# Hybrid decoder layer: VectorE scales, gates and rounds attention's result a head at a time; 32-row tile first; RG-LRU factor in four places

**Trace summary.** One profiled execution on the slowest core, in us unless ns is written; L12 is line 12 of the kernel. 1 busy time (PEld: TensorE's weight loads), 2 busy tenths in 40 slices (PEclk: granted clock), 3 DMA queues, 4 the chain that ended last, 5 costly groups with the idle time before them and its releaser, 6 DMA issues.

```text
span 818.0 us, 13334 instructions; the slowest of 8 cores (810.8 to 818.0 us)
## 1 busy us (share of the span) xinstructions
PE 746.4 (91%) x4434; PEld 397.1 (49%) x4500; DVE 494.3 (60%) x803; ACT 330.4 (40%) x678; POOL 195.6 (24%) x271
## 2 busy tenths in 40 slices
PE   3776788969898999999999999999999999999996
PEld 1533345434454454444454446666666644444442
DVE  7687889899966588833364665122222236667665
ACT  4769774778639358536435624112212200000000
POOL 4523522453223253221143112111100000111100
PEclk9999898889999999999999999999999999999999
DMA  8996520666388569172447733999944063233211
GB/s 170 167 196 169 139 78 26 168 155 141 82 187 201 99 154 197 61 165 46 104 98 158 171 112 122 190 187 187 188 86 80 1 232 107 103 104 131 78 69 60
DMA packets 49010, 105.66 MB, mean 129 GB/s; under 512 B 7336, under 2 KB 25512, under 8 KB 48432
## 3 DMA queue, kind: packets, MB, share of 16 engines
q0 software_dynamic: 11456, 39.59, 30.1%
q1 hardware_dynamic: 32160, 60.38, 23.7%
q10 hardware_dynamic: 5328, 4.85, 1.8%
HBM read 113.41 MB, written 31.04 MB: 177 GB/s over the span
## 4 chain that ended last, share of the span: by engine, by line
PE 75%; DVE 9%; ACT 7%; issue 5%; DMA 2%; POOL 1%; DVEq 0%; ACTq 0%; SPq 0%; POOLq 0%
PE ps L951 35%; PE ps L1184 18%; PE ps L773 8%; PE ps L821 4%; PE ps L786 4%; PE ps L797 2%; DVE s_bst L1639 1%; DMA s_wgu<-wgu 1%; DVE s_qB L1743 1%; ACT s_hb L1198 1%; PE ps L841 1%; PE ps L979 1%; DMA s_Rr<-xp 1%; PE ps L935 1%; ACT s_A L1370 1%
## 5 line engine op out<-in xcount | busy, mean ns | idle before, releaser
L951 PE MATMUL ps<-s_hT,s_wgu 128*128 128x512 bf16 (+3 forms) x1737 | 314.4, 339 | 6.7 <-DVE s_gst L1878 2.4
L951 PEld LDWEIGHTS ps<-s_hT,s_wgu 128*128 128x128 bf16 x1760 | 172.0, 98 | 139.9 <-issue 10.4
L1184 PE MATMUL ps<-s_wd,s_gT 128*128 128x512 bf16 x688 | 151.1, 379 | 2.2 <-DVE s_gT L1878 1.3
L1456 ACT ACTIVATE s_stmp<-ps 128x512 f32<-128x512 f32 (+3 forms) x110 | 56.6, 515 | 158.5 <-PE ps L951 147.7
L1878 DVE TENSOR_TENSOR s_gT<-s_stmp,ps 128x346 bf16<-128x346 f32 (+3 forms) x73 | 38.8, 532 | 126.1 <-PE ps L951 124.7
L1184 PEld LDWEIGHTS ps<-s_wd,s_gT 128*128 128x128 bf16 x704 | 68.7, 98 | 84.2 <-issue 1.6
L773 PE MATMUL ps<-s_hT,s_win 128*128 128x512 bf16 (+1 forms) x412 | 84.9, 357 | 4.8 <-ACT s_XL L1282 2.3
L637 POOL DMA_DIRECT2D s_wgu<-wgu x50 | 28.3, 565 | 188.4 <-PE ps L951 141.2
L1878 DVE TENSOR_TENSOR s_gst<-s_stmp,ps 128x512 bf16<-128x512 f32 x37 | 25.3, 684 | 78.6 <-ACT s_stmp L1456 36.0
L786 PE MATMUL ps<-s_win,s_hT 128*128 128x512 bf16 x247 | 63.9, 408 | 1.3 <-DVE s_qB L1743 0.5
L773 PEld LDWEIGHTS ps<-s_hT,s_win 128*128 128x128 bf16 x424 | 37.0, 100 | 48.1 <-issue 12.2
(11 more groups left out here) (191 smaller groups left out, 937.5 us busy)
## 6 DMA issues: line engine op xcount, KB each, us to landing
s_wgu<-wgu POOLq DMA_DIRECT2D x50, 512.0 KB, 8.3
s_dres<-h_d SPq DMA_DIRECT2D x16, 512.0 KB, 3.5
y_p<-s_dres SPq DMA_DIRECT2D x32, 256.0 KB, 2.0
s_X<-xp SPq DMA_DIRECT2D x13, 512.0 KB, 4.9
h_d<-s_X SPq DMA_DIRECT2D x13, 512.0 KB, 3.1
h_d<-s_Rr SPq DMA_DIRECT2D x12, 512.0 KB, 5.3
s_wd<-wd POOLq DMA_DIRECT2D x11, 512.0 KB, 14.6
s_Rr<-h_d SPq DMA_DIRECT2D x10, 512.0 KB, 5.4
```

Of the source, the lines that this page charges most:

```text
L951: m = e.matmul(ps[:, b, 0:N], lhsT=wgu[:, x, g, k, :], rhs=hT[:, k, c0:c0 + N], start=(k == 0), stop=(k == 7))
L1184: t = e.matmul(ps[0:P, b, :], lhsT=gT[:, f, c0:c0 + P], rhs=wd[:, f, 512 * half:512 * half + 512], start=(f == 0), stop=(f == NF - 1))
L1456: e.activation(out=stmp[:, 0:N], in_=ps[:, M.bank("gu", f, t, 0), 0:N], func=AF.Silu).then_inc(*up("act_done", "ev", "gu", f, t, 0))
```

**Starting point.**

| | us |
|---|---|
| median of 3 runs | 819.88 (819.54 to 823.86) |
| profiled execution: its own time | 819.57 |
| its span on the slowest core | 818.0 |
| TensorE (PE) busy | 746.4 (91%) |
| VectorE (DVE) busy | 494.3 (60%) |
| ScalarE (ACT) busy | 330.4 (40%) |
| GpSimd (POOL) busy | 195.6 (24%) |

**Reference program.**

```python
def _layer(h, conv_buf, lru_h0, gla_s0, segments, p):
    proj = jnp.einsum('btd,dc->btc', h, w_in)          # h: (B, T, 1024), after an input LayerNorm
    x_lru, g_lru, q, k, v, g_gla, a_lr = split(proj)   # 512, 512, 256, 256, 512, 512, 16
    u, conv_new = _causal_conv(x_lru, conv_buf, conv_w, conv_b)      # width 4
    r = sigmoid(blockdiag(u, ga_w) + ga_b)
    i = sigmoid(blockdiag(u, gx_w) + gx_b)
    a = exp(-LRU_C * r * softplus(-lam))
    xin = sqrt(-expm1(2.0 * log(a))) * (i * u)
    hs[t] = a[t] * hs[t-1] + xin[t]
    y_lru = hs * gelu(g_lru)
    log_a = log_sigmoid(a_lr @ al_w + al_b) / 16
    o, s = _gla_chunks(q * 64**-0.5, k, v, log_a, gla_s0, chunk)     # 4 heads, dk 64, dv 128
    o = o * lax.rsqrt(jnp.mean(o * o, -1, keepdims=True) + RMS_EPS)  # by head
    y_gla = (o * gn_g) * silu(g_gla)
    mix = concat([y_lru, y_gla]) @ w_out
    h = _layer_norm(ALPHA * h + mix, ln1_g, ln1_b)
    return _layer_norm(ALPHA * h + (silu(h @ wg) * (h @ wu)) @ wd, ln2_g, ln2_b), s, hs[-1], conv_new
```

**Change tried.** Attention's result: before, VectorE multiplied the bank by the silu gate into `sgt` (`osg`), and GpSimd multiplied that by the root factor into `ytok`, after it had raised the factor to its power. Now VectorE does both products and the rounding in one operation a head (`ytd`), later in its program; the sum for the factor (`rsum`) stands ahead of the mask. The RG-LRU factor lies in four places, in `gt`, whose former content is used up by then. The 32-row tile goes first, and its projections and evictions go into the start. The samples' states are decayed in two steps ahead of other work; some loads, stores and small copies are moved.

```diff
-    S = tile("S", [128, 2, 544], F32, at=pos[0] - 4352)
-    XO = [1, 2, 3, 4, 0] + list(range(5, 17))
...
 sync_prog
-        spill_h(5)
-        load_x(8)
+        load_S(0, 0)
+        load_S(0, 1)
         w.wait_ge(*at("xls", 3))
         e.dma_start(out=conv_s[:, :, 2, :], in_=xst[:, :, :]).then_inc(*land("st_cx", "cx"))
-        load_S(0, 0)
+        spill_h(5)
+        load_x(8)
...
 pool_prog (the load of wo also moves from here to behind ub(0, 3))
-                            in1=S[:, c % 2, lo(n):544], op=ALU.mult)
+                            in1=gt[:, c, lo(n):544], op=ALU.mult)
         def ytk(g):
             w.wait_ge(*at("ssq", g))
-            if g >= 2:
-                w.wait_ge(*at("ytok", g - 2))
             e.tensor_tensor(out=rms[:, g % 2, :], in0=rms[:, g % 2, :], in1=nhalf[:, 0:1].to_broadcast([128, 4]), op=ALU.pow).then_inc(
                 *up("pool_done", "rms", g))
-            w.wait_ge(*at("rms", g))
-            w.wait_ge(*at("osg", g))
-            if g >= 2:
-                w.wait_ge(*at("mm", "yt", g - 2))
-            e.tensor_tensor(out=ytok[:, g % 2, :].rearrange("p (h v) -> p h v", v=128),
-                            in0=sgt[:, g % 2, :].rearrange("p (h v) -> p h v", v=128),
-                            in1=rms[:, g % 2, :].unsqueeze(2).to_broadcast([128, 4, 128]), op=ALU.mult).then_inc(
-                                *up("pool_done", "ytok", g))
...
-            for c in range(3):
-                hlast(n, c)
...
-            hlast(n, 3)
...
             ytk(4 * n + 2)
+            for c in range(4):
+                hlast(n, c)
...
 pe_prog, start (the old places of the small projections, behind tile 4 and in batch 0, are gone)
-        T(0, 1, bT[0])
+        T(0, 0, bT[0])
+        T(0, 1, bT[1])
         w.wait_ge(*at("ev", "T", 0, 1))
         w.wait_ge(*at("win", 0))
+        lowrank(small, bas, 32, "as")
...
-        T(0, 4, bT[3])
         w.wait_ge(*at("win", 2))
+        bsm = room("sm")
+        for c in range(4):
+            proj(wx[c], 0, 128, small, ps[:, bsm, 32 * c:32 * c + 32], "xls", c)
+        T(0, 4, bT4)
...
 act_prog
-        for t in XO[:4]:
+        for t in range(5):
             cast(0, t)
+            if t == 2:
+                w.wait_ge(*at("mm", "as"))
+                e.activation(out=aT[:, 0:32], in_=ps[:, M.bank("as"), 0:32], func=AF.Copy).then_inc(
+                    *up("act_done", "ev", "as"))
             evT(0, t)
...
+            if t == 3:
+                w.wait_ge(*at("mm", "xls", 3))
+                w.wait_ge(*at("xl0"))
+                for c in range(4):
+                    xs = ps[:, M.bank("sm"), 32 * c:32 * c + 32]
+                    e.activation(out=U[:, c, 0:32], in_=xs, func=AF.Identity, scale=CW(c, 3), bias=CB(c)).then_inc(
+                        *up("act_done", "uts", c))
+                    if c < 2:
+                        e.activation(out=XL[:, c, 3:19], in_=xs[:, 16:32], func=AF.Copy).then_inc(*up("act_done", "xlm", c))
+                    e.activation(out=xst[:, c, :], in_=xs[:, 0:16], func=AF.Copy).then_inc(*up("act_done", "xls", c))
...
         def root(n, c):
-            v = S[:, c % 2, lo(n):544]
+            v = gt[:, c, lo(n):544]
...
             if n == 0:
                 state(0)
+            root(n, 2)
+            root(n, 3)
+            if n == 0:
+                (eviction of vs, from ahead of the roots)
             if nx:
                 cast(0, t_of(n + 1, 1))
             if n >= 1:
                 cast(1, p)
             fill(n, "w1")
-            root(n, 2)
-            root(n, 3)
             for i in range(4):
                 g = 4 * n + i
                 if i >= 1:
                     square(g - 1)
-                if (n, i) == (0, 3):
-                    samp_decay(0, 0)
+                if n == 0 and i >= 2:
+                    samp_decay(0, i - 2)
                 silu(g)
...
-            if n == 0:
-                samp_decay(0, 1)
...
 dve_prog
         stats(0, 0)
         stats(0, 1)
+        fin(0, 0)
         fin(0, 1)
...
-        fin(0, 0)
...
         def a2(n, c):
             w.wait_ge(*at("A", n, c))
-            if n >= 1 or c >= 2:
-                pn, pc = (n, c - 2) if c >= 2 else (n - 1, c + 2)
-                w.wait_ge(*at("X", pn, pc))
-            else:
-                w.wait_ge(*at("us", 3))
+            w.wait_ge(*at("iu", n, c))
             v = A[:, c, lo(n):544]
-            e.scalar_tensor_tensor(out=S[:, c % 2, lo(n):544], in0=v, scalar=0.9999999, in1=v, op0=ALU.min,
+            e.scalar_tensor_tensor(out=gt[:, c, lo(n):544], in0=v, scalar=0.9999999, in1=v, op0=ALU.min,
                                    op1=ALU.mult).then_inc(*up("dve_done", "A2", n, c))
...
         def rsum(g):
             w.wait_ge(*at("osq", g))
-            if g >= 2:
-                w.wait_ge(*at("ytok", g - 2))
...
-        def osg(g):
+        def ytd(g):
             w.wait_ge(*at("sgt", g))
-            w.wait_ge(*at("osq", g))
-            e.tensor_tensor(out=sgt[:, g % 2, :], in0=ps[:, M.bank("o", g), :], in1=sgt[:, g % 2, :], op=ALU.mult).then_inc(
-                *up("dve_done", "osg", g))
-            M.same(("ev", "o", g), ("osg", g))
+            w.wait_ge(*at("rms", g))
+            if g >= 2:
+                w.wait_ge(*at("mm", "yt", g - 2))
+            for h in range(4):
+                hs = slice(128 * h, 128 * h + 128)
+                t = e.scalar_tensor_tensor(out=ytok[:, g % 2, hs], in0=ps[:, M.bank("o", g), hs], scalar=rms[:, g % 2, h:h + 1],
+                                           in1=sgt[:, g % 2, hs], op0=ALU.mult, op1=ALU.mult)
+            t.then_inc(*up("dve_done", "ytok", g))
+            M.same(("ev", "o", g), ("ytok", g))
...
             fill(n, "kt")
-            ktev(n)
             a2(n, 0)
             a2(n, 1)
+            ktev(n)
+            a2(n, 2)
+            a2(n, 3)
...
             for i in range(4):
                 g = 4 * n + i
                 if i >= 1:
                     fill(n, "a%d" % i)
+                    rsum(g - 1)
                     mask(g)
                     statev(g)
-                if i >= 1:
-                    osg(g - 1)
-                    rsum(g - 1)
                 if i == 1:
                     lscan(n, 2)
...
                     if n >= 1:
                         mix(p + 2)
+                    ytd(g - 1)
                     lscan(n, 3)
                     fill(n, "c1")
...
                     if n >= 1:
                         mix(p + 3)
+                if i >= 2:
+                    ytd(g - 1)
+                if i == 3:
                     ytev(g - 2)
-            osg(4 * n + 3)
             rsum(4 * n + 3)
             if nx:
                 fin(0, t_of(n + 1, 3))
+            ytd(4 * n + 3)
             yl(n, 0)
```

More of the change, by code:

```diff
@@ L253, in seq @@
         return 16 if n == 0 else 32
-    XO = [1, 2, 3, 4, 0] + list(range(5, 17))
-    XIX = {t: i for i, t in enumerate(XO)}
     def xslot(t):
@@ L292, in lnix @@
     def lnix(L, t):
-        return (2 if t == 0 else XIX[t] % 2) if L == 0 else 2 + UIX[t] % 2
+        return (2 if t == 0 else (t - 1) % 2) if L == 0 else 2 + UIX[t] % 2
     def lnprev(L, t, k):
         if L == 0:
-            return XO[XIX[t] - k] if t and XIX[t] >= k else None
+            return t - k if t > k else None
         i = UIX[t]
@@ L302, in hbuf @@
     def hbuf(L, t):
-        return hb[:, XIX[t] % 2, :] if L == 0 and t < 5 else hb[:, L, :]
+        return hb[:, t % 2, :] if L == 0 and t < 5 else hb[:, L, :]
     def hbprev(L, t):
         if L == 0:
-            i = XIX[t]
-            return None if i < 2 else (0, XO[i - 2]) if i < 5 else (0, XO[i - 1])
-        return (0, 4) if UIX[t] == 0 else (1, UO[UIX[t] - 1])
+            return None if t < 2 else (0, t - 2) if t < 5 else (0, t - 1)
+        return (0, 3) if UIX[t] == 0 else (1, UO[UIX[t] - 1])
     def xrows(t):
@@ L338, in llast @@
         return max(LOADS[l], key=lambda ft: FIX[ft])
-    LOADAT = {(2, "start"): (0, 1), (2, "u3"): (2,), (2, "r0"): (3,), (2, "r1"): (4, 5), (2, "x1"): (6, 7), (2, "hl"): (8, 9),
+    LOADAT = {(2, "start"): (0, 1), (2, "u3"): (2,), (2, "r0"): (3,), (2, "r1"): (4, 5), (2, "x1"): (6, 7), (2, "hl"): (8,), (2, "y0"): (9,),
               (2, "r2"): (10,), (2, "h3"): (11,), (2, "y1"): (12,), (2, "y3"): (13, 14),
@@ L448, in sync_prog @@
         load_x(7)
+        load_S(0, 0)
+        load_S(0, 1)
+        w.wait_ge(*at("xls", 3))
+        e.dma_start(out=conv_s[:, :, 2, :], in_=xst[:, :, :]).then_inc(*land("st_cx", "cx"))
         spill_h(5)
         load_x(8)
-        w.wait_ge(*at("xls", 3))
-        e.dma_start(out=conv_s[:, :, 2, :], in_=xst[:, :, :]).then_inc(*land("st_cx", "cx"))
-        load_S(0, 0)
         w.wait_ge(*at("vs"))
@@ L458, in sync_prog @@
         load_x(9)
-        load_S(0, 1)
         w.wait_ge(*at("vs_d"))
@@ L598, in pool_prog @@
         for i in range(4):
-            rstd(0, XO[i])
+            rstd(0, 1 + i)
             load_win(2 * i)
```

(66 more changed lines are left out.)

**Estimate beforehand.** The prediction took TensorE as the limit from batch 2 on, with only its waits for other engines ahead of that to be won. Its terms, -3 -3 -1 +1 +2, gave about -4 us: 816.0 us, range 810.5 to 821.0.

**After the run.** New time over old: 1.0418, so slower.

| | before | after |
|---|---|---|
| median, us | 819.88 | 854.79 |
| ratio to before (95% interval) | 1 | 1.0418 (1.0395 to 1.0441) |
| span of the profiled execution, us | 818.0 | 853.2 |

The account below looks back on a forecast made before the run.

Parts of the forecast that it names:

- The bank's late release: Result's bank freed only behind residual addition and statistics; batch 2's filler matmul takes it eight turns later: 2 us lost.
- its worst case: Late bank release and sum ahead of mask stall TensorE 2 us in each of four batches, start gives nothing: 822 us.
- The price of the operations: VectorE's four 128-column products, 0.338 us each, take at most 1.35 us, up to 0.67 us more a group.
- the 1 us that this was to cost in batch 1: VectorE, busy 46.4 of 50 us in batch 1, has four groups at up to 0.67 us more: 1 us lost.
- 3 us from the transposes of the gated result: Batch 0: of 5.8 us in four waits for GpSimd's product, which goes, 3 us counted as won.
- 3 us from the four places of the RG-LRU factor: One transpose's 4.7 us wait for ScalarE, behind roots whose squares waited for GpSimd's multiplication, is removed: 3 us won.
- 1 us from the start, with the 32-row tile first: Start: the tile's evictions leave a stretch where TensorE waited 2.3 us, but its work delays other tiles: 1 us won.

**Why the prediction was wrong.**

The main cause of the measured outcome: the product that frees the result's bank was put behind other work in VectorE's program, and TensorE, which takes the eight banks in turn, waited for it 26.7 us in batches 1 to 3. With the bank freed where the kernel before freed it, by one more VectorE operation a group, and all else of the change left in, the ratio to the kernel before fell from 1.0418 to 1.0131: 0.0287 of 819.88 us, about 23.5 of the 34 us. With nothing added, and two of each four products moved ahead of the statistics and the residual addition (and one of GpSimd's four powers a little earlier), the ratio was 1.0184.

Point by point:

- **The bank's late release was named, and mis-sized: this is the step that failed.** The prediction followed the turns of the banks for one taker, the filler in batch 2, and put 2 us on it; its worst case was 2 us in each of four batches. Measured were 10.0 us in batch 1 (5.58, 2.98 and 1.46), 7.8 us in batch 2 (3.04, 1.60 and 3.11) and 8.8 us in batch 3 (3.12, 4.70 and 0.99). Counting eight banks on from each result gives the taker of each: in batch 1 the next group's result, an output projection and a gate projection; in batch 2 the filler, scores and the filler; in batch 3 the filler, a result and the filler. What VectorE had ahead of the product was also more than a residual addition and its statistics: a scan and another tile's statistics too, 5.6 us for the first group of batch 1, and whole normalizations for the second.
- **Most of the loss came where TensorE had almost no idle time before.** In batch 1, where TensorE had idle time before (busy 72.3 of 84.8 us), 10.0 us of these waits came with a loss of 4.2 us. From batch 2 on, where the prediction itself called TensorE the limit, 16.6 us of them came with a loss of 30.6 us. Not all of that is those waits alone: the slower clock and the late power, both below, are in it.
- **Some waits cost more than themselves.** The clock was left out of the sum. Behind a wait of 3.12 us the granted clock was 0.68 over 5.3 us, between the levels of 1.2 and 2.4 GHz, and 16 matmuls took 5.30 us where the next unit's took 3.62. It fell behind three of the four waits over 3 us in batches 2 and 3 (3.11, 3.12 and 4.70 us) and stayed at 1.00 behind that of 3.04 us; what tells them apart is open. The mean clock of the slowest core fell from 0.975 to 0.958. With the bank freed early TensorE was idle 14.1 us less and busy 6.2 us less than in the changed kernel, for the same 4500 matmuls: so the slower clock is roughly a third of what those waits cost (6.2 of 20.3 us). The Trainium skill, TensorE: Matmul & The Clock Gate, section A second HAM failure mode: psum-queue depth-cycling, tells of a kernel that cycles through banks and whose short idle times between groups make the clock fall and rise. The trace agrees with the fall and rise, with that 0.68 between stretches of 1.00.
- **The price of the operations was a fair bound and didn't matter.** At most 1.35 us was forecast for the four products, from an operation of 128 columns at 0.338 us; they took 1.12 us, for 0.68 us before. VectorE's busy time rose by 2.7 us. Of the 1 us that this was to cost in batch 1 nothing can be told apart. VectorE's work is not the cause: the kernel with the bank freed early had it 5.3 us busier still and was faster.
- **3 us from the transposes of the gated result didn't come.** They waited 5.8 us before and 5.0 us after. GpSimd's product of 1.12 us was gone, but the product now stood late in VectorE's program. Its late place costs here too: with the bank freed early and the product left in its place the transposes waited 12.9 us.
- **3 us from the four places of the RG-LRU factor didn't come either.** The wait of 4.7 us for ScalarE went; a new one of 3.6 us came, for the eviction of the samples' v, which the change put behind all four roots and whose bank TensorE needs next.
- **1 us from the start, with the 32-row tile first, didn't come.** TensorE reached batch 1's z-projection at 112.2 us, for 111.6 before. With attention's result put back as it was and all else of the change left in, the ratio was 0.9991 (0.9971 to 1.0010), at most 2.4 us won: the 4 us of these last two points together lie outside it.
- **Not seen: GpSimd's power became a wait of VectorE.** It stood behind two weight loads that waited for TensorE, and VectorE stood still 11.5 us for an operation of 1.00 us. With the bank freed early, taking these loads from ahead of it moved the ratio from 1.0131 to 1.0084, 3.9 us, with intervals that just touch.
- **The sum for the factor, ahead of the mask,** was named only for the worst case. Put back behind the gate product it moved the ratio from 1.0084 to 1.0049, 2.9 us, with intervals that overlap.

Of the 34.3 us (0.0418 of 819.88) these three steps account for 30.3: 23.5, 3.9 and 2.9. The remaining 4.0 us stay in a kernel whose VectorE still does the gate product and four products by head, these in their late place. Its transposes of the gated result waited 8.7 us in four waits, where those of the kernel before waited 6.6 in five (the 5.8, and 0.8 for which the view names another GpSimd operation), so part of it may be the place again. Whether the rest is the added work was not tried.

The new result alone in the kernel before gave 1.0375, with 28.0 us of the same waits, so this part is nearly the whole of the loss by itself. Its trace has as many matmuls recorded as that of the kernel before (4434): TensorE was idle 22.7 us longer and busy 10.6 us longer.

**What to carry to other kernels.**

When an eviction moves in its engine's program, list for each bank that it frees who takes that bank next, in every stage, and add up what the engine does ahead of it; that sum, not the operation's duration, is what TensorE can wait. The Trainium skill, Perfetto Trace Analysis, section Matmuls, asks that independent groups rotate through the banks so that evictions overlap with matmuls; the trace agrees, as no matmul of the kernel before waited for the bank of attention's result, and the changed kernel shows the other half: with eight banks in rotation, one eviction placed 5.6 us later stopped TensorE for 5.58 us. And before a product goes from the engine that makes its factor to a busier one, look at what stands ahead of the factor: a wait that was harmless on an idle engine becomes a wait of the busy one's whole program.

**What the runs showed of the hardware.**

Four products of 128 columns from a bank, with a scalar by partition, took 1.12 us in a row, 0.28 us each, while the mean duration of one is 0.341 us: their recorded spans overlap, so a row of short ones is priced by the span of the row. From SBUF, with one operand less, four took 0.85 us.
